# Router logits by token rows, two token blocks turned before their second norm, last h2 blocks finished by GpSimd

**Trace summary.** How to read it: one execution, slowest core, us unless ns; L and a number is a source line. 1 busy time by engine, 2 the same in 40 slices (tenths; PEclk the granted TensorE clock), 3 DMA queues, 4 the chain that set the end, 5 groups by cost and what they waited for, 6 DMA issues and landing times. The chain is left out here.

```text
span 3458.5 us, 48336 instructions
## 1 busy us (share of the span) xinstructions
PE 3278.0 (95%) x19680; PEld 2707.7 (78%) x19680; DVE 2290.7 (66%) x2432; ACT 1767.7 (51%) x2260; POOL 296.6 (9%) x302
## 2 busy tenths in 40 slices
PE   5899998999999999999979999969999999999995
PEld 0799998989999999999869998856666666666663
DVE  1587547656665666445574342678888888888886
ACT  2445323323333323665573233547777777777774
POOL 0100000001100000321212000000000000100000
PEclk8999999999999999999999999989999999999997
DMA  9422323545555552312335333869999999999998
GB/s 414 166 92 85 147 111 126 180 162 188 169 184 186 176 187 102 83 38 74 111 98 200 133 133 126 302 244 359 396 396 396 374 399 395 385 386 395 398 372 322
DMA packets 176358, 794.42 MB, mean 230 GB/s; under 512 B 17460, under 2 KB 70068, under 8 KB 96948
## 3 DMA queue, kind: packets, MB, share of 16 engines
q1 hardware_dynamic: 158180, 699.81, 54.1%
q0 software_dynamic: 17136, 86.91, 7.6%
q10 hardware_dynamic: 864, 5.27, 0.4%
HBM read 729.48 MB, written 62.46 MB: 229 GB/s over the span
## 5 line engine op out<-in xcount | busy, mean ns | idle before, releaser
L2559 DVE TENSOR_TENSOR expert_lo<-expert_ring,first_expert_hi 128x2048 fp32r<-128x2048 f32 x288 | 660.0, 2292 | 112.2 <-ACT first_expert_hi L2496 108.1
L2496 ACT ACTIVATE first_expert_hi<-expert_ring 128x2048 fp32r<-128x2048 f32 x285 | 546.8, 1919 | 175.3 <-PE bank L2443 175.3
L2442 PE MATMUL bank<-expert_lo,xeT_hi 128*80 128x512 f32 x1024 | 402.0, 393 | 0.0
L472 PE MATMUL bank<-h_hi,part_hi 128*128 128x320 f32 x960 | 301.5, 314 | 8.2 <-DVE part_lo_x L860 4.5
L2441 PE MATMUL bank<-first_expert_hi,xeT_hi 128*80 128x512 f32 x768 | 303.3, 395 | 1.2 <-DVE xeT_lo L2564 1.2
L2443 PE MATMUL bank<-first_expert_hi,xeT_lo 128*80 128x512 f32 x768 | 299.2, 390 | 0.0
L472 PE MATMUL bank<-h_lo,part_hi 128*128 128x320 f32 x960 | 298.3, 311 | 0.0
L860 DVE TENSOR_TENSOR part_lo_x<-part_x,part_hi 128x1024 fp32r<-128x1024 f32 x120 | 149.3, 1245 | 153.6 <-ACT part_hi L684 146.4
L2559 DVE TENSOR_TENSOR expert_lo<-expert_ring,expert_hi 128x2048 fp32r<-128x2048 f32 x96 | 219.6, 2287 | 43.5 <-ACT expert_hi L2496 43.5
L684 ACT ACTIVATE part_hi<-part_x 128x1024 fp32r<-128x1024 f32 x120 | 127.4, 1061 | 216.9 <-PE bank L472 187.4
L472 PE MATMUL bank<-s_hi,part_hi 128*128 128x320 f32 x720 | 226.6, 315 | 4.9 <-DVE part_lo_x L860 4.9
(11 more groups left out here) (406 smaller groups left out, 7624.7 us busy)
## 6 DMA issues: line engine op xcount, KB each, us to landing
expert_ring<-d_wgate SPq DMA_DIRECT2D x128, 1024.0 KB, 7.6
expert_ring<-d_wup_e SPq DMA_DIRECT2D x128, 1024.0 KB, 8.0
expert_ring<-d_wdown SPq DMA_DIRECT2D x128, 1024.0 KB, 10.3
mod_slot<-d_wmod SPq DMA_DIRECT2D x56, 1024.0 KB, 6.2
part_b<-d_win SPq DMA_DIRECT2D x90, 512.0 KB, 3.2
front_ring<-d_wmod SPq DMA_DIRECT2D x40, 1024.0 KB, 8.1
front_ring<-d_win SPq DMA_DIRECT2D x29, 1024.0 KB, 4.7
d_proj<-out_rows POOLq DMA_DIRECT2D x86, 320.0 KB, 2.4
```

The lines of the kernel that those rows point to most:

```text
L472: mm = pe.matmul(part_bank[j][:, 0:HALF_T], w, a[:, kk, :], start=(kk == 0 and x == 0), stop=(kk == HALF_K - 1 and x == 2))
L2442: pe.matmul(out[0:CAP, :], a_hi, lo, start=False, stop=False)
L2496: act.activation(w_hi[n % NSPLIT][:], w[:, n % NSLOT].rearrange("p (k n) -> p k n", n=HALF), ACT.Copy).then_inc(s["we_high"], 1)
L2559: dve.tensor_tensor(w_lo[n % NSPLIT][:], w[:, n % NSLOT].rearrange("p (k n) -> p k n", n=HALF), w_hi[n % NSPLIT][:].bitcast(F32), ALU.subt ...
```

**Timings so far.**

- median of 3 runs: 3461.47 us (3459.26 to 3461.48)
- profiled execution: 3460.3 us, its span 3458.5 us
- mean granted TensorE clock: 0.977
- PE / PEld busy: 3278.0 us (95%) / 2707.7 us (78%)
- DVE / ACT / POOL busy: 2290.7 us (66%) / 1767.7 us (51%) / 296.6 us (9%)
- last projection product to first gather: about 2266 us to 2321 us of the span

**Computes.**

```python
y = y @ p['w_out'][l]                                   # output projection of the mixer
x = x + gate1 * rmsnorm(y, p['post1_gain'][l])          # x1
h = rmsnorm(x, p['pre2_gain'][l]) * (1 + scale2) + shift2   # h2
aff = jax.nn.softmax((h @ w_router).astype(jnp.float32), axis=-1)
gate, idx = lax.top_k(jnp.swapaxes(aff, 1, 2), cap)     # each expert picks its tokens
xe = h[bi, idx]                                         # gathered rows go to the experts
```

**Change tried.** Blocks 0 to 2 keep their path. For blocks 3 and 4 the product y·gain is taken straight from PSUM by VectorE during the projection (`gain_sum`), and x1 is then one fused pass (`scale_add`). TensorE turns x1 itself, not h2; the router weights are multiplied by the channel gain a2 once (`gained_wr`), and the logits of these blocks are r1 · (x1 @ gained_wr) + shift @ wr, where the shift term is one more set of 16 products (`shift_logits`). All logits products now take the turned tokens (128x128) as the stationary operand and the weights (128x16) as the moving one, so logits come out with tokens on partitions and the copies and turns of the logits go. The turned block 3 is copied by VectorE instead of ScalarE. h2 of blocks 3 and 4, now needed only by the gather, is finished by GpSimd: block 3 after one VectorE pass (one add on GpSimd), block 4 after a ScalarE scale (a multiply and an add on GpSimd), and stored.

```diff
@@ logits_bank
-            return k.bank[0][0:N_EXP, t * P:(t + 1) * P] if t < 3 else k.bank[1][0:N_EXP, (t - 3) * P:(t - 2) * P]
+            return k.bank[0][:, t * N_EXP:(t + 1) * N_EXP] if t < 3 else k.bank[t - 2][:, 0:N_EXP]
@@ GpSimd
+                for t in (3, 4):
+                    pool.wait_ge(s["h2_scaled3" if t == 3 else "h2_scaled4"], 1)
+                    if t == 4:
+                        pool.tensor_tensor(y2[:, t, :], y2[:, t, :], row[1, 1][:], ALU.mult)
+                        pool.drain()
+                    pool.tensor_tensor(y2[:, t, :], y2[:, t, :], row[2, 1][:], ALU.add)
+                    pool.drain()
+                    pool.dma_start(k.d_h2[t * P:(t + 1) * P, :], y2[:, t, :]).then_inc(s["h2_stored"], 16)
@@ TensorE
+                def turn(t):
+                    src = y2[:, t, :] if t < 3 else xb[t % 2][:]
...
                 def logits(t):
-                            mm = pe.matmul(out, wr[:, kk, :], hT[t % 2][:, kk, :], start=(kk == 0), stop=(kk == KT - 1))
+                            mm = pe.matmul(logits_bank(t), hT[t % 2][:, kk, :], (wr if t < 3 else gained_wr)[:, kk, :],
+                                           start=(kk == 0), stop=(kk == KT - 1))
+                def shift_logits():
+                    for kk in range(KT):
+                        mm = pe.matmul(shift_bank, k.s2[:, kk, 1:2].to_broadcast([P, P]), wr[:, kk, :],
+                                       start=(kk == 0), stop=(kk == KT - 1))
...
-                pe.wait_ge(s["evicted"], N_FILLS)
-                turn_h(0)
-                turn_h(1)
+                pe.wait_ge(s["z_made"], 4)
+                turn(0)
+                turn(1)
                 logits(0)
-                turn_h(2)
+                shift_logits()
+                turn(2)
                 logits(1)
                 logits(2)
-                turn_h(3)
-                turn_logits(0)
+                turn(3)
+                turn(4)
                 logits(3)
-                turn_h(4)
+                turn_affinities(0)
                 logits(4)
-                turn_affinities(0)
-                turn_logits(1)
                 turn_affinities(1)
@@ ScalarE
                 copy_turned(0)
+                copy_turned(1)
                 second_norm(3)
-                copy_turned(1)
+                copy_turned(2)
                 second_norm(4)
-                copy_turned(2)
-                copy_logits(0)
-                copy_turned(3)
+                exponentials(0)
                 copy_turned(4)
-                exponentials(0)
-                copy_logits(1)
                 exponentials(1)
+                scale_last()
@@ VectorE
+                def gain_sum(c, t):
+                    f = out_fill(c, t)
+                    dve.tensor_tensor(y2[:, t, 512 * c:512 * (c + 1)], fill_bank(f)[:],
+                                      row[0, 1][:, 512 * c:512 * (c + 1)], ALU.mult).then_inc(s["z_made"], 1)
+                def scale_add(t):
+                    dve.scalar_tensor_tensor(out=xb[t % 2][:], in0=y2[:, t, :], scalar=rs[:, t:t + 1], in1=xb[t % 2][:],
+                                             op0=ALU.mult, op1=ALU.add).then_inc(s["x1_done"], 1)
...
+                dve.tensor_tensor(gained_wr, wr[:], k.a2[:, :, 1].unsqueeze(2).to_broadcast([P, KT, N_EXP]), ALU.mult)
                 for m in range(2, KT):
+                    if m % 4 == 1:
+                        gain_sum(m // 4 - 1, 3)
                     low(2 * KT + m)
+                    if m % 4 == 1:
+                        gain_sum(m // 4 - 1, 4)
...
-                scale_y(3)
-                add_x(3)
-                scale_y(4)
-                add_x(4)
-                scale_x1(3)
-                shift(3)
-                scale_x1(4)
-                shift(4)
+                scale_add(3)
+                scale_add(4)
+                dve.tensor_copy(shift_row, shift_bank)
+                first_root(3)
+                dve.scalar_tensor_tensor(out=y2[:, 3, :], in0=xb[1][:], scalar=r1[:, 3:4], in1=row[1, 1][:],
+                                         op0=ALU.mult, op1=ALU.mult).then_inc(s["h2_scaled3"], 1)
+                for b in range(4):
+                    dve.wait_ge(s["turned"], 12 + b + 1)
+                    dve.tensor_copy(hT[1][:, 4 * b:4 * b + 4, :], h4(k.bank[4 + b][:])).then_inc(s["copied3"], 1)
                 subtract_max(0)
+                first_root(4)
                 normalise(0)
```

More of the change, by code:

```diff
@@ L1859, in phase_merge @@
             "y_zeroed", "wr_in", "meaned", "rooted", "x1_done", "x1_rooted", "h2_done", "turned", "copied", "logits",
-            "logits_copied", "logits_back", "sub", "exp", "aff", "affT", "chosen", "choice_turned", "x1_stored", "h2_stored")}
+            "logits_copied", "logits_back", "sub", "exp", "aff", "affT", "chosen", "choice_turned", "x1_stored", "h2_stored", "squared", "z_made", "copied3",
+            "copied4", "weights_gained", "shift_turned", "r1_made", "h2_scaled3", "h2_scaled4")}
         row_in = [k.sem(f"mg_row_in{v}") for v in range(3)]
@@ L1880, in fill_bank @@
             return k.bank[f % 8]
+        gained_wr = k.const[:, C_TRI:C_TRI + KT * N_EXP].rearrange("p (k n) -> p k n", n=N_EXP)
+        shift_row = k.const[:, C_NEG:C_NEG + N_EXP]
+        shift_bank = k.bank[1][:, 2 * N_EXP:3 * N_EXP]
         def logits_bank(t):
-            return k.bank[0][0:N_EXP, t * P:(t + 1) * P] if t < 3 else k.bank[1][0:N_EXP, (t - 3) * P:(t - 2) * P]
-        def back_bank(group):
-            return k.bank[2][:, 256:256 + TT * N_EXP] if group == 0 else k.bank[0][:, 256:256 + TT * N_EXP]
+            return k.bank[0][:, t * N_EXP:(t + 1) * N_EXP] if t < 3 else k.bank[t - 2][:, 0:N_EXP]
         with nc.Block() as block:
@@ L1925, in _ @@
                     pool.dma_start(k.d_x1[t * P:(t + 1) * P, :], xb[t % 2][:]).then_inc(s["x1_stored"], 16)
-                    pool.wait_ge(s["h2_done"], 4 * t + 4)
-                    pool.dma_start(k.d_h2[t * P:(t + 1) * P, :], y2[:, t, :]).then_inc(s["h2_stored"], 16)
+                    if t < 3:
+                        pool.wait_ge(s["h2_done"], 4 * t + 4)
+                        pool.dma_start(k.d_h2[t * P:(t + 1) * P, :], y2[:, t, :]).then_inc(s["h2_stored"], 16)
                     if t + 2 < TT:
@@ L1930, in _ @@
                         pool.dma_start(xb[t % 2][:], k.d_x[(t + 2) * P:(t + 3) * P, :]).then_inc(x_in[t % 2], 16)
+                pool.wait_ge(row_in[1], 32)
+                pool.wait_ge(row_in[2], 32)
+                for t in (3, 4):
[5 more added lines that the diff above has]
+                    pool.drain()
+                    pool.dma_start(k.d_h2[t * P:(t + 1) * P, :], y2[:, t, :]).then_inc(s["h2_stored"], 16)
                 pool.wait_ge(s["y_zeroed"], 16 * TT * (D // 512))
@@ L1977, in out_tile, with wait_copied @@
                     mm.then_inc(s["tile_used"], 1)
-                def turn_h(t):
+                def wait_copied(t, b):
+                    if t < 3:
+                        pe.wait_ge(s["copied"], 4 * t + b + 1)
+                    else:
+                        pe.wait_ge(s["copied3" if t == 3 else "copied4"], b + 1)
+                def turn(t):
+                    src = y2[:, t, :] if t < 3 else xb[t % 2][:]
+                    if t >= 3:
+                        pe.wait_ge(s["x1_done"], t + 1)
@@ L1980, in turn_h @@
                     for b in range(4):
-                        pe.wait_ge(s["h2_done"], 4 * t + b + 1)
+                        if t < 3:
+                            pe.wait_ge(s["h2_done"], 4 * t + b + 1)
                         if t > 0:
-                            pe.wait_ge(s["copied"], 4 * (t - 1) + b + 1)
+                            wait_copied(t - 1, b)
                         for j in range(4):
                             kk = 4 * b + j
-                            mm = pe.transpose(k.bank[4 + b][:, j * P:(j + 1) * P], y2[:, t, kk * P:(kk + 1) * P], k.ident)
+                            mm = pe.transpose(k.bank[4 + b][:, j * P:(j + 1) * P], src[:, kk * P:(kk + 1) * P], k.ident)
@@ L1987, in turn_h @@
                         mm.then_inc(s["turned"], 1)
                 def logits(t):
-                    out = logits_bank(t)
                     for b in range(4):
-                        pe.wait_ge(s["copied"], 4 * t + b + 1)
+                        wait_copied(t, b)
                         for j in range(4):
                             kk = 4 * b + j
-                            mm = pe.matmul(out, wr[:, kk, :], hT[t % 2][:, kk, :], start=(kk == 0), stop=(kk == KT - 1))
+                            mm = pe.matmul(logits_bank(t), hT[t % 2][:, kk, :], (wr if t < 3 else gained_wr)[:, kk, :],
+                                           start=(kk == 0), stop=(kk == KT - 1))
@@ L1996, in logits @@
                     mm.then_inc(s["logits"], 1)
[L1998 to L2003, removed]
+                def shift_logits():
+                    for kk in range(KT):
```

(103 more changed lines are left out.)

**Estimate beforehand.** It took the serial stage after projection as limited by VectorE's passes, then by TensorE's order: turns 10 us, products 15.6, waits 3, softmax and turning 2.5, so the copy comes 6 us earlier. It predicted 3456 us, 3450.5 to 3461.5.

**Effect.** The edit hardly moved the run time (+0.45%).

The changed kernel takes 3475.01 us (median of 6 runs, 3470.50 to 3480.09) against 3460.80 us before (3457.26 to 3461.72). The ratio is 1.0045, with a 95% interval of 1.0036 to 1.0055: slower by 0.45%, outside the predicted range of 3450.5 to 3461.5 us and beyond the slower case that was named with it (3469). The profiled execution took 3479.02 us, 4 us above the median, so differences read from its trace come out somewhat larger than the medians'.

A forecast was written before the change was run, and what follows sets the result against it.

The forecast's parts named there:

- the slower case that was named with it: Sample choice: GpSimd's passes and VectorE's choice slow each other, gather waits for block 4, about 3469 us; slower: chance 0.06.
- the price of the router products: Router logits on TensorE: a set with 128 stationary and 16 moving columns takes 2.6 us, never more than 3.9.
- The sum itself: Projection to sample choice: turns, products, waits, softmax and turning from 2266.3 bring the copy to about 2295, 6 us earlier.
- VectorE's eight passes over blocks 3 and 4: Router stage before the change: TensorE's last logits wait for these passes; afterwards only two fused passes precede x1.
- the prediction's aside: Router stage: at 3.6 us a set, a gain of only 1 or 2 us would be left.
- The stage is serial: Between projection and experts: what the chain loses before 2301 us should reach the end nearly one for one.
- VectorE's extra passes during the projection: Projection: VectorE's extra 0.6 us passes fit its idle time.
- GpSimd's passes cost 4.5 us each: h2 of block 4: GpSimd's two passes cost 4.56 us each, from about 2295.5.
- its last store: Block 4 before the gather: store issued near 2305, landing by about 2311, just before the indices at 2314.

**Why the prediction was wrong.**

**The main cause.** The kernel is 0.45% slower because the granted clock of TensorE falls from 1.00 to 0.50 (2.4 to 1.2 GHz) in the middle of the router stage. What TensorE did before it fell were the new logits products, which load 128 stationary columns (turned tokens) and move 16 (router weights). With nothing altered but the moving columns, 128 instead of 16, the clock stayed at 1.00 and the kernel took 3461.9 us, a ratio to the kernel before of 1.0006 (0.9997 to 1.0016), against 3475.0 us and 1.0045 (1.0036 to 1.0055) with 16. The exchange of operands put alone into the kernel before made that kernel 0.27% slower (3470.0 us) with the same fall. So more than half of the loss needs no other part of the change; the set of products for the shift term adds to it (the changed kernel without it was 6.9 us faster), and keeping the clock up takes nearly all of it away. Idle time of TensorE does not explain the fall: from 2266 to 2282 us of its span the kernel before was idle for 2.5 us, the changed kernel for 0.75 us ahead of its first fall, and the clock of the kernel before stayed at 1.00.

**What the prediction left out.** The step that failed is the price of the router products. The prediction put a set of 16 products at 2.6 us and at 3.9 us at the very most, from durations of the profile before, and never asked whether the new products would keep the clock that those durations had. That clock was 1.00, as windows of the kernel before show:

```profile
2266.00:2274.00 8.00, 6.71 (x60) 6.01 (x59) 5.99 (x5) 4.52 (x9) 0.53 (x1) 1.00 0.98 375
2274.00:2282.00 8.00, 6.80 (x61) 5.69 (x59) 7.78 (x7) 7.51 (x14) 0.00 (x0) 1.00 0.99 386
...
2290.00:2298.00 8.00, 7.19 (x63) 5.76 (x60) 1.50 (x9) 3.96 (x7) 0.00 (x0) 1.00 1.01 423
```

In the trace after, a set takes 3.64 us at first and 6.85 us later, so the six sets take 34.5 us where the prediction counted 15.6. A block's turn takes 1.9 us and then about 3.2 to 3.65, and the way from the row means to the copy of the sample affinities takes 49.8 us instead of 33.6. From 2268.7 to 2314.8 us TensorE is recorded as busy without a gap; the busy share cannot show this. The prediction's case for a slower time was another one: GpSimd's passes and VectorE's choice hindering each other, and a late store of h2. Neither came about. The Trainium skill, page "TensorE: Matmul & The Clock Gate", section "What's actually happening", names the same two levels, ties the clock to how busy the array has been and gives the lower one to an idle array; here the two levels agree, but the clock fell in windows with 2.00 of 2.00 us busy, so the measurement decides that busy time in the profile is no assurance.

**The set of products was mis-sized even at full clock.** The prediction put a set at 2.6 us, since 16 moving columns seemed cheaper than 128. It is 3.6 to 3.7 us in all three shapes that ran at clock 1.00: 16 stationary and 128 moving columns (7.16 us for two sets), 128 and 16 (3.64), 128 and 128 (3.74). So moving 16 columns instead of 128 saved nothing here. In the Trainium skill, the same page, section "LDWEIGHTS (loading the stationary operand)", the load time is the number of its columns divided by 1.2 per ns, about 107 ns for 128 columns; by it the 32 loads of a set are 3.4 us, an estimate from that page. The trace agrees at clock 1.00 (3.64 us) and not at 0.50 (6.85 us). That the load is what holds the new form at this price is not shown, as no run had 16 columns on both sides. The sum itself did not come out either: its terms (10 us of turns, 15.6 of products, 3 of waits, 2.5 of softmax and turning) lead from 2266.3 to 2297.4, 3.7 us earlier than before, and not to 2295; at 3.6 us a set they lead to 2303.4, 2.3 us later than before, where the prediction said that 1 or 2 us would be left.

**VectorE was not what held up the end of the stage.** The prediction said that the last logits wait for VectorE's eight passes over blocks 3 and 4. The profile before shows otherwise, in the timelines of TensorE and VectorE (VectorE's last h2 pass is L2210):

```profile
2285.26 2.50 DVE L2210 TENSOR_TENSOR y_parts<-y_parts,late_row 128x512 f32<-128x512 f32 x4
```

```profile
2285.13 1.97 PE L1986 MATMUL bank<-const,y_parts 128*128 128x128 f32 x16
2287.03 0.35 PE L2001 MATMUL bank<-const,logitsT 16*128 16x16 f32 x3
2287.32 3.67 PE L1995 MATMUL bank<-h2T,w_router 128*16 128x128 f32 x32
2290.91 1.97 PE L1986 MATMUL bank<-const,y_parts 128*128 128x128 f32 x16
2292.81 3.67 PE L1995 MATMUL bank<-h2T,w_router 128*16 128x128 f32 x32
```

VectorE ended at 2287.76 and TensorE came to turn that block at 2290.91, back to back with its own work. At the end of the stage TensorE was already the limit, so VectorE's passes over these blocks held nothing up there, while the shift term gave TensorE a sixth set of 3.7 us. This is read from the trace; no run took away the passes alone. It fits that hardly any gain was left with the clock held: the way from the row means to the sample affinities was 32.8 us with 128 moving columns, and 34.6 us with the old operands, where the copies and turns of the logits are back, against 33.6 before. That the prediction's aside, 1 or 2 us left at 3.6 us a set, came near the 0.8 us of the way was luck, as its own terms give a loss.

**What held.** The stage is serial and what it gains or loses reaches the end: in the profiles the first expert product starts 18.5 us later (2330.77 to 2349.24) and the span is 18.7 us longer. VectorE's extra passes during the projection fitted its idle time: the last projection product starts at 2265.84 us in both profiles. GpSimd's passes cost 4.5 us each as read from the profile before, its last store was out about 4 us ahead of the indices, and VectorE's choice was not slowed by them: a maximum over 512 tokens took 0.68 us in both profiles, and the way from the copy of the affinities to the indices was 19.3 us with those passes and without them (18.9 in the kernel before).

**What else was lost.** Beside the 16.2 us of the way, 1.8 of the 18.5 us come from the wait for the first gathered rows (5.90 to 7.66 us). GpSimd's first indirect transfer took 2.79 us instead of 0.97. It is not GpSimd's arithmetic: with 128 moving columns and those passes left out it still took 2.79 us, and the wait was 7.48 us. In the profiles it goes with VectorE's first pass over the expert weights, which now starts 0.34 us ahead of the transfer and in the kernel before started 0.01 us behind it; the transfer ends 0.84 us after that pass. No run moved that pass alone, and why it starts earlier stays open.

**What to carry to other kernels.**

Which operand is stationary is a question of the clock as well as of the product's price: with 128 columns loaded, moving 16 cost about the same a set as moving 128 (3.64 and 3.74 us), and only the first ended at half clock, so repeated columns can be the faster choice (3461.9 against 3475.0 us here). Read the granted clock by windows beside the busy share, and price a new product form at both levels unless a row shows that form holding the clock. Before crediting passes taken off an engine, compare the time it finishes with the time its consumer really starts: if the consumer is back to back, it is the limit, and work added to it is paid (the changed kernel without the shift set was 6.9 us faster, for a set of 6.0).

**What was not expected of the hardware.**

- An array that the profile shows busy 2.00 of 2.00 us can sit at a granted clock of 0.50 for over 20 us, and was back near 1.00 at the end of the turns of blocks 3 and 4, which move 128 columns. The runs that lost the clock also spread more: 9.6 us over 6 runs with the change, 9.0 over 10 without its shift set and 5.7 over 8 with the exchange alone, against 3.1 over 10 in either changed kernel that held it; the kernel before spread by 7.1 us over 29. That the spread comes from where the clock falls was not tested.
- At clock 1.00 the fp32 product set took 3.6 to 3.7 us with 16 columns loaded and 128 moved, with 128 and 16, and with 128 and 128; 16 on both sides was not tried.
- Where GpSimd starts the transfer of a gather during one of VectorE's 2.29 us passes over expert weights, its record ends 0.78 to 0.84 us after that pass, in all 103 such gathers of the seven traces. So a start of VectorE that is 0.35 us earlier goes with a first transfer that is 1.8 us longer.
